# An expert ring of 18 buffers instead of 16, expert loops by three, and a loading queue that waits for the work's own counts

## What was changed

The ring has 18 buffers, with `mbx[:, 0:2*D]` and `gv[0]` as the new ones; the bias `bgu` moves to the place of the cosine and sine tables, and the last sums to the ring's first two buffers. The loops go by groups of three experts, with the last two experts behind the loop. In the mixer, TensorE no longer waits for its own results to count `unit_used`; the loading queue waits for the semaphores that the work increments anyway.

```diff
@@ -40,9 +40,9 @@
 GU_UNITS = KD
 DN_UNITS = KF // 2
 UPE = GU_UNITS + DN_UNITS
-RING = 16
+RING = 18
 OUT_BANK = 4
-GROUP = 4
+GROUP = 3
 LAPS = GROUP * UPE // RING
 OWN = 12
 MIX_RING = 6
...
@@ -195,7 +195,8 @@
         actT = oT[:, 512:1024]
         tg, tu, ts = zT[:, 384:896], oT[:, 1024:1536], oT[:, 1536:2048]
         swt = zT[:, 0:NT * P]
-        bgu = mbx[:, 0:2 * F // P * NE]
+        at = CONST["cos"][0]
+        bgu = cst[:, at:at + 2 * F // P * NE]
         rt = zT[:, 384:1024]
         bdn = mbx[:, 2 * D:3 * D]
         lv = const("level")
...
@@ -259,7 +260,7 @@
         def slot(i):
             if i < OWN:
                 return ring[:, i * UNIT:(i + 1) * UNIT]
-            return (hT[:, :], rows[:, :], mod[:, D:3 * D], mod[:, 3 * D:5 * D])[i - OWN]
+            return (hT[:, :], rows[:, :], mod[:, D:3 * D], mod[:, 3 * D:5 * D], mbx[:, 0:2 * D], gv[0])[i - OWN]
 
         def landed_count(g):
 
...
@@ -274,11 +275,19 @@
 
         def wait_used(engine, i):
 
-            rows_so_far = sum(kind == "row" for kind, _ in units[:i + 1])
-            if units[i][0] == "row":
-                engine.wait_ge(s["row_v"], rows_so_far)
+            kind = units[i][0]
+            if kind == "row":
+                engine.wait_ge(s["row_v"], sum(k == "row" for k, _ in units[:i + 1]))
+            elif kind in ("bra", "brb"):
+                engine.wait_ge(s["ya_ps"], 4 if i < BR0 + 2 else 8)
+            elif kind == "o":
+                engine.wait_ge(s["mix_ps"], i - O0 + 1)
             else:
-                engine.wait_ge(s["unit_used"], i + 1 - rows_so_far)
+                name = max((n for n in UNIT_OF if UNIT_OF[n] <= i), key=UNIT_OF.get)
+                if kind == "ada" and i == UNIT_OF[name]:
+                    engine.wait_ge(s["ada_half"], int(name[-1]) + 1)
+                else:
+                    engine.wait_ge(s["proj"], turns(name))
 
         block = ctx.enter_context(nc.Block())
 
...
@@ -318,10 +327,10 @@
                     sp.dma_start(wba[:, :].rearrange("p (k n) -> p k n", k=KD),
                                  A["w_in"][:, 2048:2056].rearrange("(k p) n -> p k n", p=P)).then_inc(s["wba_in"], 16)
 
-            def group(e0, g0):
+            def group(e0, g0, size):
 
                 last = None
-                for g in range(g0, GROUP * UPE):
+                for g in range(g0, size * UPE):
                     before = g - RING
                     de, u = before // UPE, before % UPE
                     if de != last:
...
@@ -340,11 +349,16 @@
                     sp.wait_ge(s["x1"], NT)
                 elif g == OWN + 2:
                     sp.wait_ge(s["h2"], 4)
+                elif g == OWN + 4:
+                    sp.wait_ge(s["mod_v"], 4)
+                elif g == OWN + 5:
+                    sp.wait_ge(s["hb1"], NT)
                 load(g // UPE, g)
             sp.wait_ge(s["tab_v"], 1)
-            group(0, RING)
+            group(0, RING, GROUP)
             with sp.Fori(1, NE // GROUP) as n:
-                group(n * GROUP, 0)
+                group(n * GROUP, 0, GROUP)
+            group(NE // GROUP * GROUP, 0, NE % GROUP)
             for i in range(2 * NT):
                 t, c = i // 2, (i % 2) * 512
                 sp.wait_ge(s["fo"], i + 1)
...
@@ -1203,12 +1219,6 @@
                 return slot(i % MIX_RING).rearrange("p (k n) -> p k n", k=k)
 
             sil3 = silc.rearrange("p (k n) -> p k n", n=32)
-
-            def finish_turn(ins, name):
-
-                ins.then_inc(s["proj"], 1)
-                pe.wait_ge(s["proj"], turns(name))
-                pe.sem_inc(s["unit_used"], 1)
 
             def ada_pair(name):
 
...
@@ -1221,8 +1231,8 @@
                         ins = pe.matmul(B[use % 2][32 * q:32 * q + 32, n * BLK:(n + 1) * BLK], sil3[:, k, :], w[:, k, :],
                                         start=(k < 4), stop=(k >= 4), tile_position=(0, 32 * q))
                     if n == 0:
-                        ins.then_inc(s["unit_used"], 1)
-                finish_turn(ins, name)
+                        ins.then_inc(s["ada_half"], 1)
+                ins.then_inc(s["proj"], 1)
 
             def shift_scale_columns(q):
 
...
@@ -1497,9 +1507,6 @@
                     pe.wait_ge(s["ya_v"], j - 1)
                     branch(1, j)
                 branch(0, j).then_inc(s["ya_ps"], 1)
-                if j % 4 == 3:
-                    pe.wait_ge(s["ya_ps"], j + 1)
-                    pe.sem_inc(s["unit_used"], 2)
 
             for n in range(4):
                 w = unit(O0 + n)
...
@@ -1512,8 +1519,6 @@
                         ins = pe.matmul(B[n % 2][:, t * BLK:(t + 1) * BLK], hTk[:, k, t * P:(t + 1) * P], w[:, k, :],
                                         start=(k == 0), stop=(k == KD - 1))
                 ins.then_inc(s["mix_ps"], 1)
-                pe.wait_ge(s["mix_ps"], n + 1)
-                pe.sem_inc(s["unit_used"], 1)
 
             def keep_busy(n, b=6):
 
...
@@ -1648,13 +1653,17 @@
 
 
             pe.sem_inc(s["ctr"], 1)
-            with pe.Fori(0, NE // GROUP) as n:
-                e0 = n * GROUP
-                for r in range(GROUP):
-                    first = pe.value_load(table[0:1, bass.ds(e0 + r, 1)], min_val=0, max_val=MAXJ)
-                    end = pe.value_load(table[0:1, bass.ds(e0 + (r + 1), 1)], min_val=1, max_val=MAXJ)
+            def group(n, size):
+                for r in range(size):
+                    e = n * GROUP + r
+                    first = pe.value_load(table[0:1, bass.ds(e, 1)], min_val=0, max_val=MAXJ)
+                    end = pe.value_load(table[0:1, bass.ds(e + 1, 1)], min_val=1, max_val=MAXJ)
                     with pe.Fori(first, end) as j:
                         job(j, n, r)
+
+            with pe.Fori(0, NE // GROUP) as n:
+                group(n, GROUP)
+            group(NE // GROUP, NE % GROUP)
             J = pe.value_load(table[0:1, NE:NE + 1], min_val=NE, max_val=MAXJ)
             pe.wait_ge(s["y_a"], J + 1)
             pe.wait_ge(s["c_a"], J + 1)
```

More of the change, by code:

```diff
@@ L208, in build @@
         names = """const_in x_in small_in col_in wba_in x2_in rows_in modb_in bdn_in silu_c zeros sq_x ss_x ssx_e rt_x col_ps h_ok
-            unit_used row_v proj conv ract a_read sq_k ss_ps ss_e rtn qk_n ba_ps ba_sb bat_ps ax axe g_ok cum_ps
+            ada_half row_v proj conv ract a_read sq_k ss_ps ss_e rtn qk_n ba_ps ba_sb bat_ps ax axe g_ok cum_ps
             cum_a cum_v tr_ps ktok gcb_ps dt_v dt_a egb_a bb_ps kk_ps lt_v qk_v l_ps t1_v a_ps m_v x_ps tt_v
@@ L1162, in _ @@
             done[0] = 0
+            final = ring[:, 0:2 * D]
             def settle_end():
@@ L1168, in gained @@
                 dve.wait_ge(s["fss"], i + 1)
-                chain(v.tensor_tensor(gv[0][:, i * 512:(i + 1) * 512], B[OUT_BANK + i][:, :], GF[:, (i % 2) * 512:(i % 2 + 1) * 512], ALU.mult))
+                chain(v.tensor_tensor(final[:, i * 512:(i + 1) * 512], B[OUT_BANK + i][:, :], GF[:, (i % 2) * 512:(i % 2 + 1) * 512], ALU.mult))
             for i in range(3):
@@ L1184, in _ @@
                     a = slice(t * D + q * 512, t * D + (q + 1) * 512)
-                    v.scalar_tensor_tensor(out=xs[:, a], in0=gv[0][:, a], scalar=rsc[:, 10 + t:11 + t], in1=xs[:, a],
+                    v.scalar_tensor_tensor(out=xs[:, a], in0=final[:, a], scalar=rsc[:, 10 + t:11 + t], in1=xs[:, a],
                                            op0=ALU.mult, op1=ALU.add).then_inc(s["fo"], 1)
```

## The program it belongs to

```python
mod = silu(c) @ w_ada[l] + b_ada[l]
h = rmsnorm(x, g_pre_mix[l]) * (1 + scale_m) + shift_m
y = hybrid_mixer(h, w_in[l], conv_w[l], a_log[l], dt_bias[l], g_dn_out[l], w_br_a[l], w_br_b[l], w_o[l])
x = x + gate_m * rmsnorm(y, g_post_mix[l])
h = rmsnorm(x, g_pre_ffn[l]) * (1 + scale_f) + shift_f
y = routed_moe(h, w_router[l], b_router[l], w_gu[l], b_gu[l], w_down[l], b_down[l])
x = x + gate_f * rmsnorm(y, g_post_ffn[l])
...
def expert_block(args):
    tok, e = args
    gu = x[tok] @ w_gu[e] + b_gu[e]
    gate = jnp.minimum(gu[:, :D_FF], SWIGLU_LIMIT)
    up = jnp.clip(gu[:, D_FF:], -SWIGLU_LIMIT, SWIGLU_LIMIT)
    act = (up + 1) * gate * jax.nn.sigmoid(SWIGLU_ALPHA * gate)
    return act @ w_down[e] + b_down[e]
```

## Baseline

| what | value |
|---|---|
| median of 3 runs | 1355.45 us (1354.63 to 1356.05) |
| the profiled execution's time | 1355.57 us |
| its span | 1353.3 us |
| PE busy | 1297.8 us (96%) |
| DVE busy | 425.3 us (31%) |
| q1 (weight transfers) | 460.39 MB, 86.1% of 16 engines' span |
| expert stage on PE | from 376.05 us |

### Its profile

The page is one execution under the profiler, slowest core; times in us unless marked ns, Lnnn a source line. Parts: engine busy times, 40 slices in busy tenths (PEclk is TensorE's granted clock), DMA queues, the critical chain, the costliest instruction groups (busy, mean ns, idle before and its releaser), DMA issues.

```text
span 1353.3 us, 21007 instructions
## 1 busy us (share of the span) xinstructions
PE 1297.8 (96%) x7962; PEld 654.4 (48%) x7963; DVE 425.3 (31%) x1098; ACT 296.7 (22%) x471; POOL 9.3 (1%) x20
## 2 busy tenths in 40 slices
PE   4999999999999999999999999999999999999886
PEld 2788888878833433433433433333343343343332
DVE  1386897332711311221221131131131131131113
ACT  2252002321321221221221122122122122121212
POOL 0010000000000000000000000000000000000000
PEclk9899999999899999999999999999999999999999
DMA  9766488167389999999999999569999999999996
GB/s 312 261 207 201 136 270 275 68 258 266 156 319 417 417 418 418 417 417 418 418 418 418 418 418 417 207 242 419 418 418 395 420 417 417 417 418 418 418 418 251
DMA packets 130701, 468.62 MB, mean 346 GB/s; under 512 B 8800, under 2 KB 61168, under 8 KB 97776
## 3 DMA queue, kind: packets, MB, share of 16 engines
q1 hardware_dynamic: 127408, 460.39, 86.1%
q0 software_dynamic: 1648, 6.60, 1.3%
q10 hardware_dynamic: 1616, 1.23, 0.4%
HBM read 467.13 MB, written 1.05 MB: 346 GB/s over the span
## 4 chain that ended last, share of the span: by engine, by line
PE 71%; SPq 18%; DMA 8%; issue 2%; DVE 2%; ACT 1%; DVEq 0%; ACTq 0%
PE bank L1610 25%; SPq L305 17%; PE bank L1643 13%; PE bank L1193 12%; DMA ring<-in_w_gu 4%; PE bank L1593 4%; PE bank L1578 3%; PE bank L1512 2%; DMA ring<-in_w_ada 2%; DMA mod<-in_w_gu 2%; PE bank L1478 2%; PE bank L1624 2%; PE bank L1375 1%; PE bank L1633 1%; PE bank L1387 1%
## 5 line engine op out<-in xcount | busy, mean ns | idle before, releaser
L1610 PE MATMUL bank<-ring,oT 128*64 128x512 f32 x1792 | 396.1, 594 | 12.1 <-DMA ring<-in_w_gu 12.1
L1610 PEld LDWEIGHTS bank<-ring,oT 128*64 128x64 f32 x1792 | 126.5, 137 | 275.7 <-issue 239.7
L1140 DVE COPY gates<-bank 128x512 f32<-128x512 f32 x37 | 25.6, 692 | 654.8 <-PE bank L1610 654.8
L1643 PE MATMUL bank<-ring,oT 128*64 128x512 f32 x928 | 205.5, 595 | 0.0
L1193 PE MATMUL bank<-hT,ring 128*128 128x256 f32 x640 | 142.7, 380 | 0.6 <-PE bank L1193 0.6
L1193 PEld LDWEIGHTS bank<-hT,ring 128*128 128x128 f32 x640 | 120.3, 190 | 19.7 <-issue 4.1
L593 ACT ACTIVATE gates<-bank 128x512 f32<-128x512 f32 x37 | 22.1, 597 | 465.5 <-PE bank L1610 465.5
L1643 PEld LDWEIGHTS bank<-ring,oT 128*64 128x64 f32 x928 | 64.2, 137 | 120.6 <-issue 117.3
L1593 PE MATMUL bank<-gates 64*128 64x512 f32 x304 | 75.5, 615 | 0.7 <-ACT gates L602 0.7
L1578 PEld LDWEIGHTS bank<-cst,qkv 128*128 128x128 bf16 x1824 | 55.3, 98 | 31.1 <-issue 31.1
L1610 PE MATMUL bank<-mod,oT 128*64 128x512 f32 x288 | 65.7, 594 | 3.3 <-DMA mod<-in_w_gu 3.3
(11 more groups left out here) (314 smaller groups left out, 1072.7 us busy)
## 6 DMA issues: line engine op xcount, KB each, us to landing
ring<-in_w_gu SPq DMA_DIRECT2D x192, 1024.0 KB, 18.5
ring<-in_w_down SPq DMA_DIRECT2D x96, 1024.0 KB, 21.9
mod<-in_w_gu SPq DMA_DIRECT2D x32, 1024.0 KB, 19.4
ring<-in_w_ada SPq DMA_DIRECT2D x24, 1024.0 KB, 7.9
ring<-in_w_in SPq DMA_DIRECT2D x22, 1024.0 KB, 9.3
hT<-in_w_gu SPq DMA_DIRECT2D x16, 1024.0 KB, 20.0
rows<-in_w_gu SPq DMA_DIRECT2D x16, 1024.0 KB, 18.1
mod<-in_w_down SPq DMA_DIRECT2D x16, 1024.0 KB, 21.6
```

The source lines that it names most:

```text
L1610: ins = pe.matmul(B[n][64 * half:64 * half + 64, :], xg[:, u * SLOTS:(u + 1) * SLOTS], w[:, half * F + n * 512:half * F + (n + 1) * 512], ...
L1643: ins = pe.matmul(B[2][64 * half:64 * half + 64, :], actT[:, f * SLOTS:(f + 1) * SLOTS], w[:, (f % 2) * D + half * 512:(f % 2) * D + (half ...
```

## Timing with the edit

Run time went down by 1.5%.

| | median | range | ratio to before (95% interval) |
|---|---|---|---|
| before | 1355.75 us (4 runs) | 1354.63 to 1357.97 | |
| changed | 1335.91 us (4 runs) | 1335.31 to 1337.23 | 0.9853 (0.9836 to 0.987) |

The change makes the kernel 19.8 us faster. The spans of the two profiled executions differ by 1353.3 - 1335.0 = 18.3 us, and the traces say where these went.

What follows compares the result with a forecast made beforehand. TensorE was taken to pace the mixer and transfers to bound the expert stage. Mixer 3 us, two more buffers 5 us and earlier loads 3 us gave 1355.4 - 3 - 5 - 3 = 1344.4 us; predicted 1344.5 us, range 1339 to 1350.

Steps and rivals of the forecast that it cites:

- the three sources of the gain: Mixer waits removed 3 us, two more buffers at the last full ring 5 us, earlier loads at the expert stage's start 3 us.
- The mixer: TensorE's 32 waits for its own last matmul go: 8 us at most at 0.25 us each, 3 us counted.
- Two more buffers: Expert stage, ring last full near 1050 us: two more 1.05 MB buffers at 418 GB/s take 5.0 us off the remainder.
- The head start: Expert stage's start: two new loads fit idle transfers at 360 to 380 us, so TensorE starves less; 3 us counted.
- loops by three and the code behind them: Expert loops: two more turns, and fresh code near the end where TensorE waits for transfers anyway; nothing counted.
- the forecast's slower case: New tail and two more turns stall TensorE or loading queue some 4 us each, deeper queue gives nothing: about 1358 us; 0.03.

## Looking back

### Why the prediction was wrong

The forecast was 1344.5 us, between 1339 and 1350; 1335.91 us was measured. The direction was right, and so were the three sources of the gain. One term of the sum, the mixer's, was mis-sized by more than the range allowed, on a wrong reading of the waits and a wrong overlap.

**The mixer, forecast 3 us, measured 10.4 us: the step that failed.** TensorE had waited at 32 places for its own last matmul, then incremented a counter, before it went on. The forecast priced a place at 0.25 us, from the 0.2 to 0.3 us of idle time that the list of waits shows, capped the sum at 8 us, and then counted only 3 us, on the argument that the rest would return as waits for VectorE or for a bank. Both were wrong:

- The list of waits shows part of the price. In the output projection a turn of 32 matmuls took 7.16 us busy and 0.14 to 0.29 us idle with the wait and the increment, 7.19 and 0.04 us with the wait alone, and 6.91 us with neither. That is 0.39 to 0.54 us for a place, not 0.25 us. Over the mixer (the table below) the waits alone cost 6.9 us, of which 6.2 us were booked as busy time. With the increments behind them 5.6 us of the 10.4 us showed as idle time and 4.8 us as busy time. The Trainium skill says of this ("Perfetto Trace Analysis", Tensor Engine Instruction (MATMUL, LD_WEIGHTS)) that the end of a matmul is an estimate of the profiler, and that its semaphore is updated only after PSUM has acknowledged the write. This trace agrees on the first point: all 128 matmuls of the changed kernel's output projection are booked with 0.379 us, while they start 0.216 us apart. No run here shows the second.
- Nothing came back. From the first matmul on `wba` to the end of the output projection the kernel took 299.46 us before and 289.09 us changed; TensorE was at work in 97% of that stretch before, so its own losses were the kernel's. No new wait for VectorE came up, and waits for weight loads came to 0.9 us. Of the 10.4 us the waits are 6.9 and the increments behind them 2.8; the 0.7 us left are within the 0.8 us by which the stretch differs between profiles of the same mixer.

| mixer's stretch | us | TensorE busy | idle |
|---|---|---|---|
| before: wait and increment | 299.46 | 291.5 | 8.0 |
| changed: neither | 289.09 | 286.7 | 2.4 |
| changed, the waits put back | 295.94 | 292.9 | 3.0 |
| changed, waits and increments put back | 298.75 | 290.8 | 8.0 |
| changed, increments alone put back | 289.59 | 287.2 | 2.4 |

**The main cause of the measured outcome** is thus the time that TensorE lost in the mixer by waiting for its own last matmul and counting behind it. The mixer's part of the change alone gave 1345.66 us against 1356.0 us, 10.3 of the 19.8 us; the ring's part alone gave 1348.42 us, 7.6 us.

**Two more buffers, forecast 5.0 us, measured 4.9 us.** The forecast had the end stand on the moment when TensorE frees a buffer near 1050 us, plus the transfers still to come, and that remainder get shorter by two loads of 2.5 us. The expert stage is 37 jobs, counted from 0, and the lead is how much earlier the same matmul of a job runs than in the kernel before. It grew by 4.89 us between jobs 31 and 33, where the transfers take over the pace, and the gap moved (0.86 at 1040 to 1050 us before, 0.85 at 1030 to 1040 us changed). With the first loads of the new buffers held back, this gain stayed, at 5.35 us. Over the six profiles with 18 buffers it was 4.0 to 5.3 us.

**The head start, forecast 3 us, measured 4.85 us.** The two new loads do fit into the idle time ahead of the first job (a share of 0.01 from 370 to 376 us before), and the starvation of two jobs, 27.74 and 28.01 us instead of 25.45 us, is gone. The forecast took the gaps in PE's busy time, 1.6 us in 480 to 600 us and as much again further on, for the whole starvation. The starved job there took 2.29 us longer, because here too a part of the wait is booked as busy. Held back until the first job had begun, the two loads cured none of it (0.64 us of 4.85 us, and with 16 buffers and the mixer's part alone it is 0.61 us too), and the kernel took 1340.49 us instead of 1335.91 us.

**The last jobs, where the forecast counted nothing for loops by three and the code behind them: 0.9 us lost, cause open.** All profiles with 18 buffers lose 0.2 to 1.4 us against the kernel before in the last jobs (0.92 in the changed kernel). From job 31 to the end they keep 3.7 to 4.1 us (4.0 in the changed kernel) of the gain of two more buffers. The profile with the mixer's part alone, 16 buffers and the loop by four, loses nothing (12.03 us ahead at job 33, 12.06 at job 36). Which part of it does that, the two experts behind the loop, the loops by three, or the longer queue of transfers, was not tried and stays open. While TensorE set the pace, no loop boundary showed: up to job 31 each of the changed kernel's jobs took 25.45 us. The stalls of 4 us of the forecast's slower case did not occur.

The account of the trace: 10.37 + 4.85 + 4.89 - 0.92 - 0.84 (the mixer's first matmul on `wba` came at 41.64 us instead of 40.80 us) = 18.35 us, against 18.3 us of span. With 10.4 and 4.85 in place of 3 and 3, and the 0.9 lost, the forecast's own sum would have been 1355.4 - 10.4 - 5.0 - 4.85 + 0.9 = 1336.1 us. These terms come from the same trace, so their sum is an account and no test.

### What to carry to other kernels

An engine's wait for its own last result is to be priced by its effect on the spacing of the work, not by the idle time beside it: compare how far apart the turns start where they end in such a wait with the same matmuls in a piece that has none. When the engine is the bottleneck of that stage, let whoever needs the event wait on the semaphore that the work increments anyway, and count the whole price as gain. For a ring of buffers, two gains are separate: what the ring holds when the consumer starts, and how far the stream is ahead when the ring is full for the last time before the transfers take over.

### What was unexpected in the hardware

An increment on TensorE's own queue had a price that depended on what stood ahead of it. In the output projection the turns start 7.23 us apart with a wait alone. With the wait and an increment behind it they start 7.30, 7.45 and 7.45 us apart, so the increment adds 0.07 to 0.22 us. With the increment alone they start 6.91 us apart, as with neither.

The routing behind the mixer, the same instructions in all kernels, from the end of the output projection to the first job, took 33.3 to 37.4 us. PE's record there has 256 to 258 matmuls. Windows of that stretch, for the kernel with the increments alone:

```profile
329.71:363.02 33.31, 29.35 (x256) 25.72 (x255) 24.95 (x78) 11.94 (x24) 0.00 (x0) 0.95 0.55 222
```

for the kernel before:

```profile
340.26:375.98 35.72, 32.72 (x258) 29.41 (x257) 25.04 (x78) 12.05 (x24) 0.00 (x0) 0.86 0.38 149
```

and for the kernel with wait and increment:

```profile
338.59:375.96 37.37, 34.37 (x258) 30.29 (x257) 25.03 (x78) 12.05 (x24) 0.00 (x0) 0.82 0.50 198
```

The granted clock, the third number from the right, goes with the duration: 0.95, 0.86, 0.82. So it is in all eight profiles: 33.3 and 33.4 us at 0.95, 35.7 or 35.8 us at 0.86 in four, 37.4 us at 0.82 in two. The matmuls there, nearly the same number of them, are busy for 29.4, 32.7 and 34.4 us, and these 5.0 us cover the whole 4.1 us between the shortest and the longest; the share of the transfers (0.55, 0.38, 0.50) does not go with the duration. In this stretch TensorE is idle or on small matmuls between VectorE's steps, and part of it is granted only 1.2 GHz of the 2.4 (0.50 from 355 to 360 us in the kernel before). That moves the time by up to 4 us from profile to profile. Each kernel has one profile here, so whether the kernel or the single run decides it stays open. The comparisons use the stretch ahead of the routing for this reason.
